# Expert stage of a hybrid encoder step: other row capacities by class, and another order of the places in a block

**Profile.** How to read it: one execution, slowest core, us unless ns; L and a number is a source line. 1 busy time by engine, 2 the same in 40 slices (tenths; PEclk the granted TensorE clock), 3 DMA queues, 4 the chain that set the end, 5 groups by cost and what they waited for, 6 DMA issues and landing times.

```text
span 1136.2 us, 23708 instructions
## 1 busy us (share of the span) xinstructions
PE 1011.0 (89%) x9215; PEld 614.3 (54%) x9215; DVE 465.9 (41%) x1174; ACT 358.1 (32%) x874; POOL 363.8 (32%) x453
## 2 busy tenths in 40 slices
PE   3899997889988997789989989999999999999674
PEld 1698896556775454444544545555555555555310
DVE  5427893046204646624543464332222222232233
ACT  4433432234324547731113222222222222222211
POOL 2233334322241024233112444443444434434100
PEclk9899999899988996789979999999999999999899
DMA  9422225555218000022018699999999989998697
GB/s 358 161 78 81 81 78 189 196 196 186 96 59 316 1 1 1 1 57 85 37 34 344 252 341 343 379 411 389 348 355 411 353 298 344 394 354 279 202 410 295
DMA packets 79807, 249.83 MB, mean 220 GB/s; under 512 B 24442, under 2 KB 24558, under 8 KB 77262
## 3 DMA queue, kind: packets, MB, share of 16 engines
q1 hardware_dynamic: 49184, 181.25, 43.3%
q0 software_dynamic: 30512, 67.07, 16.2%
HBM read 307.79 MB, written 44.27 MB: 310 GB/s over the span
## 4 chain that ended last, share of the span: by engine, by line
PE 77%; DMA 11%; DVE 3%; ACT 3%; issue 3%; POOL 2%; SPq 0%; DVEq 0%; POOLq 0%; ACTq 0%
PE bank L2088 20%; PE bank L2106 11%; PE bank L2070 5%; PE bank L1573 5%; PE bank L1574 5%; PE bank L1575 5%; PE bank L1896 4%; DMA pairs<-pair_dram 4%; PE bank L1679 2%; DMA ada_third<-in_w_ada 2%; PE bank L1601 2%; DMA w_stage<-in_w_in 2%; PE bank L1990 2%; DMA w_stage<-in_w_ada 2%; PE bank L1824 2%
## 5 line engine op out<-in xcount | busy, mean ns | idle before, releaser
L2088 PE MATMUL bank<-slot,xt 128*32 128x256 f32 x4224 | 242.0, 381 | 14.9 <-issue 13.2
L2088 PEld LDWEIGHTS bank<-slot,xt 128*32 128x32 f32 x4224 | 141.7, 110 | 130.7 <-issue 56.4
L1573 PE MATMUL bank<-h_hi,w_hi 128*128 128x288 f32 x464 | 142.3, 307 | 0.0
L1574 PE MATMUL bank<-h_lo,w_hi 128*128 128x288 f32 x464 | 139.1, 300 | 0.0
L1575 PE MATMUL bank<-h_hi,w_lo 128*128 128x288 f32 x464 | 138.8, 299 | 0.0
L2106 PE MATMUL bank<-slot,hid_t 128*32 128x512 f32 x1056 | 127.0, 598 | 0.7 <-ACT hid_t L1538 0.7
L1205 POOL DMA_INDIRECT slot<-in_w_moe,idx_w x60 | 61.5, 1026 | 144.8 <-DVE out_rows L2587 46.6
L789 POOL TENSOR_TENSOR w_lo<-w_stage,w_hi 128x1024 fp32r<-128x1024 f32 x28 | 67.1, 2395 | 106.8 <-ACT w_hi L1269 106.8
L1532 ACT ACTIVATE sg<-bank 128x128 f32<-128x128 f32 x66 | 18.3, 278 | 258.4 <-PE bank L2088 258.4
L1573 PEld LDWEIGHTS bank<-h_hi,w_hi 128*128 128x128 f32 x464 | 89.8, 194 | 12.2 <-issue 11.8
L2581 DVE TENSOR_TENSOR hid<-sg,bank 128x128 f32<-128x128 f32 x66 | 19.0, 287 | 185.4 <-issue 138.9
(11 more groups left out here) (397 smaller groups left out, 1482.5 us busy)
## 6 DMA issues: line engine op xcount, KB each, us to landing
slot<-in_w_moe SPq DMA_DIRECT2D x192, 512.0 KB, 7.3
w_stage<-in_w_ada SPq DMA_DIRECT2D x32, 512.0 KB, 5.2
pairs<-pair_dram SPq DMA_DIRECT2D x16, 1024.0 KB, 10.5
w_stage<-in_w_in SPq DMA_DIRECT2D x29, 512.0 KB, 3.6
resid<-in_w_ada SPq DMA_DIRECT2D x2, 2048.0 KB, 13.4
w_out_sb<-in_w_out SPq DMA_DIRECT2D x1, 4096.0 KB, 14.4
o_t<-in_x_t SPq DMA_DIRECT2D x4, 576.0 KB, 5.6
feat<-in_w_ada SPq DMA_DIRECT2D x1, 2048.0 KB, 17.8
```

Source lines behind the costliest of these rows:

```text
L1573: mm(out, hi_w, hi_x, start=first, stop=False)
L1574: mm(out, hi_w, lo_x, start=False, stop=False)
L2088: ins = mm(bank[2 + i % 2][r, 0:2 * P], xt[:, i % 2, k, r], slot_of(place_no)[:, 2 * P * k:2 * P * (k + 1)], start=(k == 0), stop=(k == KD ...
```

**Old kernel.**

| | before |
|---|---|
| median of 3 runs | 1140.03 us (1134.94 to 1140.99) |
| the profiled execution | 1137.94 us, span 1136.2 us |
| busy share of TensorE, VectorE, ScalarE, GpSimd | 89%, 41%, 32%, 32% |
| mean granted clock of TensorE | 0.946 |
| moved by DMA | 249.83 MB, mean 220 GB/s |

**Computes.**

```python
def _moe(h, l, w_router, b_router, w_e_gate, w_e_up, w_e_down, ...):
    t = h.reshape(-1, shp[-1])                      # 576 tokens of 1024
    s = jax.nn.sigmoid((t @ w_router[l]).astype(jnp.float32))
    _, sel = lax.top_k(s + b_router[l], TOP_K)      # 8 of 64 experts
    ...                                             # gates from s, normed, x 2.5
    for e0 in range(0, N_EXPERTS, EXPERT_GROUP):
        a = jnp.einsum('nd,edf->nef', t, w_e_gate[l, es])     # f = 128
        u = jnp.einsum('nd,edf->nef', t, w_e_up[l, es])
        hid = jax.nn.silu(a) * u * gates[:, es, None]
        out = out + jnp.einsum('nef,efd->nd', hid, w_e_down[l, es])
```

**Patch.** The fixed units of a block fall from 51 to 50: the second class has 8 units for 9, the fourth 4 for 3, the seventh and eighth 2 for 3, the eleventh 2 for 1. The places beyond rise from 15 to 16 a block, so that a block keeps 66 units and the kernel 66 steps. The order of a block is another one, now of 32 entries, and two of the slots, 8 and 9, may be used by places of the last five steps as well.

```diff
-CAPACITY = (13, 9, 4, 3, 3, 3, 3, 3, 2, 2, 1, 1, 1, 1, 1, 1)
-BEYOND, N_OVER = 1, 60
+CAPACITY = (13, 8, 4, 4, 3, 3, 2, 2, 2, 2, 2, 1, 1, 1, 1, 1)
+BEYOND, N_OVER = 1, 64
...
-BLOCK = (("rank", 6), ("over", 4), ("rank", 12), ("over", 3), ("over", 13), ("rank", 0), ("over", 1), ("rank", 11),
-         ("over", 0), ("rank", 10), ("over", 2), ("rank", 13), ("rank", 1), ("over", 7), ("rank", 15), ("over", 8),
-         ("over", 9), ("rank", 3), ("rank", 7), ("over", 12), ("rank", 9), ("rank", 14), ("over", 11), ("over", 6),
-         ("rank", 2), ("over", 14), ("rank", 5), ("over", 5), ("rank", 8), ("over", 10), ("rank", 4))
+BLOCK = (("rank", 9), ("over", 7), ("over", 2), ("over", 9), ("rank", 4), ("rank", 2), ("rank", 15), ("over", 8),
+         ("over", 12), ("rank", 0), ("over", 3), ("over", 1), ("rank", 7), ("rank", 14), ("over", 0), ("rank", 6),
+         ("rank", 3), ("over", 15), ("rank", 12), ("over", 13), ("over", 14), ("over", 4), ("rank", 11), ("rank", 1),
+         ("over", 10), ("over", 11), ("rank", 10), ("rank", 13), ("over", 5), ("over", 6), ("rank", 8), ("rank", 5))
...
-SLOT_END = {7: N_STEPS - 3, 8: N_STEPS - 5, 9: N_STEPS - 5}
+SLOT_END = {7: N_STEPS - 3}
```

**Predicted.** The prediction took TensorE as busy for nearly all of the expert stage, its matmuls unchanged, so only gaps could move: of 13.2 us about 6 go, 1140.0 - 6 = 1134 us, range 1124 to 1147.

**Effect.** Slower: a run takes 1.7% more time than it did.

The changed kernel took 1156.26 us (median; 1153.83 to 1158.53) beside 1137.49 us for the kernel before: a ratio of 1.0169, with a 95% interval of 1.0138 to 1.0201. It is slower by about 19 us. (The kernel before stands ahead with 1140.03 us, from three runs; a fourth is in here.)

What follows compares the result with a forecast made beforehand.

Steps and rivals of the forecast that it cites:

- The sum: Expert stage: about 6 of the 13.2 us of gaps ahead of L2088 go, so 1140.0 - 6 = 1134 us.
- Requests on GpSimd, mostly empty, lie off the path.: Expert stage: four more GpSimd requests at about 1 us each, mostly empty, were claimed to lie off the path.
- The nine gaps are weights or token rows that came late.: TensorE's nine gaps ahead of L2088, 13.2 us, taken as late weights or token rows, given DMA share 0.97.
- The live places: Places beyond that move weights: about 14 before, between 8 and 18 after, each about 4.3 us of transfer.
- the strongest rival that was named, four more live places: Expert stage: 17 us more transfer, half shown as gaps, time about 1149 us; slower given 0.24.
- The new order spreads the live ones a little.: Expert stage: the new order begins with smaller places and spreads the weight-moving ones a little; no separate size given.

**Why the prediction was wrong.**

**The main cause.** TensorE waits for weights of places that no expert was given. Such a place still has its request to the DMA, which moves no weights, and TensorE still waits until it has landed. A request leaves only when the down product of the slot's former place is through. The change left 28 places beyond with a slack of three steps or fewer, the steps between the end of a slot's former place and its next use, where 16 had that; with three, 5.6 us remain, and an empty request took 6.5 us in the median, up to 11.7. Waits ahead of the gate and up product rose from 13.2 to 27.2 us. All 15 waits for slots of over 0.3 us that the changed kernel had from step 2 on ended with an empty request of this kind. With 52 of the 55 empty requests left out, and all else kept, the changed kernel fell from 1156.3 to 1121.1 us (0.988 of the kernel before, for 1.017), and its waits to 3.1 us. That is more than the change had cost, since the kernel before waits for such requests too.

**The sum.** The prediction took 6 us off the 13.2 us of waits, without saying which would go; they rose by 14.0. The steps took 18.1 us longer: 14.0 us of it are these waits; two more steps behind a gap at the low clock are 3.3; 0.8 us is left over. What follows the steps took the same time.

**"Requests on GpSimd, mostly empty, lie off the path."** This step failed. The prediction priced them by the 1 us for which GpSimd is busy with each, and did not look at their landing: seven microseconds in the median, listed beside that very request in the rows that the prediction used. An empty request ends a wait just as a full one does.

**"The nine gaps are weights or token rows that came late."** Half right. They were late requests for slots, but eight of the nine were for places without an expert, so no bytes of their own had made them late; none was for token rows. The DMA share of 0.97 was read as the cause. But it fell from 0.96 and 1.00 to 0.85 and 0.83 in the changed kernel's two worst stretches of 50 us while the waits doubled.

**The live places.** The estimate of 14 before, from the bytes of the software queue, was exact, and the range of 8 to 18 after held the true 9. The bytes fell by 7.9 MB. The time went the other way, because the bytes of these places were not what the stage waited for. For the same reason the strongest rival that was named, four more live places, was the wrong one: the time came out slower with five fewer.

**"The new order spreads the live ones a little."** This was read off the list and not counted. What had to be counted was the slack of every place, live or not, and it can be had from the program without running it. Four slots serve the places beyond: with 60 places in 66 steps a slot is held for 66 x 4 / 60 = 4.4 steps by each on average, with 64 for 4.1. That leaves little room where three steps are too few even for an empty request, and the change's order used it badly, with three such places in one step at the worst (a wait of 5.1 us).

**Capacities or order?** What each does goes through slack. The new capacities in an order chosen for slack took 1135.0 us, level with the kernel before (ratio 1.002, 0.998 to 1.0061), so 64 places with 55 empty requests need not cost anything. The old order with one place more, on the new capacities, took 1148.7 us, 11.0 us of it one wait for a place that moves weights, which the added place had left two steps. The new order on the old capacities took 1163.9 us: there three places that move weights have three steps, and the three longest waits, 19.3 us in sum, end with them or with an empty request issued just behind them. Under the new capacities no place that moves weights is that short after the first step, so in that order the five loads saved were worth some microseconds (1.0169 of the kernel before for 1.0262); they did not make up for the empty places left short. The order decided which places were short of slack, and that set the time. The two slots set free for the last five steps were free in all of these runs and not tried apart; the changed kernel's waits in these steps are one, of 2.0 us.

**Why an empty request takes so long.** This is argued, not shown. A request that moves no weights is still not nothing to the DMA: with 52 of them left out the software queue handled 20736 packets for 28224, which is 144 for each request, at almost the same bytes (51.95 MB for 51.98). These packets share the DMA engines with the weights: in the stage of the changed kernel the software queue took 27.2% of the 16 engines' time and the fixed loads' queue 58.6%. Over the 95 empty requests from step 4 on of the two kernels, the time to land rose with the megabytes of weights under way at their issue (correlation 0.76 to 0.80). A straight line through them, as an estimate, starts at 4.1 to 4.5 us and rises by about 1.1 us for each MB where a load under way is counted whole, by about 2 us where only what is left of it is counted. This is read from the traces only; no run took the other loads away. The Trainium skill, in DMA: Bandwidth & Descriptors, section "Anatomy of one DMA — SWDGE (gpsimd) path", gives a fixed part of about 2.0 us, which it calls nearly constant, plus the bytes. Here requests with no bytes took 3.5 to 11.7 us in the changed kernel, so the measurement decides: beside other loads that part is not constant. The same page of the Trainium skill, in "Queues, rings and completion order", says that an engine takes turns between its queues packet by packet. A request whose packets are slowed by other queues' loads, without waiting for all of them to end, fits that, though no run here isolates it.

**What to carry to other kernels.**

A request that turns out empty still has to land before its consumer goes on: price it by issue to landing under load, not by its bytes or by the issuing engine's busy time. When buffers are reused by a fixed plan, count for each use the time from the release of the buffer to the need, and hold the shortest ones against the measured landing; order, number of uses and number of buffers all act through that count. Taking a buffer from one class for another pays only if the class that gives it can spare the slack.

**What the runs showed of the hardware that was not expected.**

- Requests whose indices are all out of range are not free: GpSimd was busy for 65 us with 64 requests, 55 of them empty, and an empty one took 6.5 us in the median to land.
- A gap costs more than its length once it brings the clock down. Behind the 5.1 us gap the 64 matmuls took 5.25 us for 3.64, at a mean granted clock of 0.72 in that stretch. Gaps of 2.1 and 2.2 us at two other steps had the same effect, while one of 2.4 us at step 3 had none, so length alone doesn't tell.
- The page's count of memory reads rose, from 307.79 to 314.08 MB, while the software queue moved 7.86 MB less. The 6.29 MB are four requests of 1.57 MB, the four that were added, and with 52 requests left out the count was 232.29 MB, lower by 52 times 1.57: it seems to go by what requests ask for. The queue's bytes are the ones to go by.
